# First adaLN norm of a two-layer streaming encoder: input blocks scaled in place, low halves on VectorE, square sums on TensorE

### Which function is being tuned?

```python
def _rmsnorm(x, g):
    y = x * lax.rsqrt(jnp.mean(x * x, axis=-1, keepdims=True) + EPS)
    return y * g

def _modulate(x, g, shift, scale):
    return _rmsnorm(x, g) * (1.0 + scale[:, None, :]) + shift[:, None, :]

c_act = silu(c)
mod = c_act @ ada_w[l] + ada_b[l]          # D x 6D, all layers
sh1, sc1, g1, sh2, sc2, g2 = split(mod, 6)
h = _modulate(x, norm1_g[l], sh1, sc1)
# layer 0: forgetting attention on h @ w_in, then x + g1 * y
# then the conv FFN; layer 1: sliding window attention with shared K/V, conv FFN; last norm
```

### What was edited?

- Square sums: TensorE multiplies each of the 8 squared blocks by the 1/D matrix and accumulates them in PSUM; VectorE's adds are gone.
- VectorE scales each X block in place by coefficient and root in one instruction; ScalarE makes the coefficient (scale * gain + gain) and writes the high half with the shift as bias; the full value `hfA` is no longer written. The low half is (X + shift) - high on VectorE, and GpSimd only splits weights.
- The first adaLN rows have ten places (5 pairs) instead of six.
- ScalarE's high halves of weight tiles 0 and 1 come behind the root instead of ahead of it.
- On SyncE's queue z_raw and weight tile 0 come ahead of the rows; the constants, formerly on ScalarE's queue, come last, behind the rows.

```diff
--- before.py
+++ after.py
@@ -120,7 +120,7 @@
 MODS = [(G_N1, M_SC1, M_SH1), (G_N2, M_SC2, M_SH2), (G_KV, M_KV + 8, M_KV),
         (G_N1 + 8, M_L1 + M_SC1, M_L1 + M_SH1), (G_N2 + 8, M_L1 + M_SC2, M_L1 + M_SH2)]
 ADA0 = 2 * KT
-ADA_RING = 6
+FIRST_ROWS = 5
 
 
 
@@ -265,9 +265,7 @@
         X = at("X", [P, KT, T], F32, 96)
         sqA = at("sqA", [P, 2, T], F32, 128)
         splE = at("splE", [P, 2, D], F32R, 168.5)
-        tnA = at("tnA", [P, 2, T], F32, 136)
-        ada_raw0 = at("ada_raw0", [P, ADA_RING, D], F32, 144)
-        hfA = at("hfA", [P, 2, T], F32, 176.5)
+        ada_raw0 = [at(f"ada_raw0_{i}", [P, 2, D], F32, kb) for i, kb in enumerate((144, 152, 160, 136, 176.5))]
         rstdA = at("rstdA", [P, T], F32, 184.75)
         zb = at("zb", [P, T], F32, 156.5)
         za = at("za", [P, T], F32, 160.5)
@@ -275,7 +273,6 @@
         lf = at("lf", [P, T], F32, 160.5)
         lf_sum = at("lf_sum", [P, T], F32, 176.5)
         z_raw = at("z_raw", [P, KT * NH], F32, 208.5)
-        ssA = at("ssA", [P, T], F32, 204.5)
         bias16 = at("bias16", [P, T], F32, 188.75)
         ones16 = at("ones16", [P, T], F32, 193)
         pad_s = at("pad_s", [P, T], F32, 197)
@@ -369,7 +366,7 @@
         w_loP, w_loD = sem("w_loP"), sem("w_loD")
         w_used = sem("w_used")
         z_in, z_hi, z_lo = sem("z_in"), sem("z_hi"), sem("z_lo")
-        sqA_done, ssA_done, sumA_ps = sem("sqA_done"), sem("ssA_done"), sem("sumA_ps")
+        sqA_done, sumA_ps, coefA = sem("sqA_done"), sem("sumA_ps"), sem("coefA")
         rtA, rsA = sem("rtA"), sem("rsA")
         tnA_done, hA_hi, hA_lo = sem("tnA_done"), sem("hA_hi"), sem("hA_lo")
         pj_ps, pj_hi, pj_lo = sem("pj_ps"), sem("pj_hi"), sem("pj_lo")
@@ -480,18 +477,21 @@
             xk = x_t.rearrange("k p s -> p k s")
             for j in range(4):
                 sp.dma_start(X[:, 2 * j:2 * j + 2], xk[:, 2 * j:2 * j + 2]).then_inc(x_in[j], 16)
+            sp.dma_start(z_raw[:], w_z).then_inc(z_in, 16)
+            load(0)
             for k in range(KT):
-                slot = 2 * k % ADA_RING
-                if 2 * k >= ADA_RING:
-                    sp.wait_ge(ada_step, 2 * k - ADA_RING + 2)
-                sp.dma_start(ada_raw0[:, slot:slot + 2],
+                if k >= FIRST_ROWS:
+                    sp.wait_ge(ada_step, 2 * (k - FIRST_ROWS) + 2)
+                sp.dma_start(ada_raw0[k % FIRST_ROWS][:],
                              ada_t[2 * k:2 * k + 2].rearrange("b p k -> p b k")).then_inc(ada0_in[k], 16)
-                if k == 0:
-                    sp.dma_start(z_raw[:], w_z).then_inc(z_in, 16)
-                    load(0)
-                    load(1)
-                elif k < 3:
+                if k < 2:
                     load(1 + k)
+                if k == 3:
+                    load(3)
+            for dst, src in ((id_f, ident), (bf_s, b_f), (sink_s, sinks), (conv_s, conv), (valid_s, valid)):
+                sp.dma_start(dst[:], src).then_inc(const_in, 16)
+            sp.dma_start(causal_f[0:QR], causal).then_inc(causal_in, 16)
+            sp.dma_start(pad_s[0:NH], pad).then_inc(gate_in, 16)
 
             ahead = T_ATT + 4 + AHEAD_A
             for t in range(4, ahead):
@@ -552,18 +552,8 @@
             pool.tensor_scalar(z_w[:, 0], z_raw[:], 1.0, 1.0, ALU.mult, ALU.mult).then_inc(z_hi, 1)
             pool.wait_ge(z_hi, 1)
             pool.tensor_tensor(z_w[:, 1], z_raw[:], z_w[:, 0].bitcast(F32), ALU.subtract).then_inc(z_lo, 1)
-            split(0)
-            split(1)
-            for k in range(KT):
-                if k == 1:
-                    split(2)
-                if k == 3:
-                    split(SPL_A)
-
-                pool.wait_ge(hA_hi, k + 1)
-                for q in QUARTERS:
-                    last = pool.tensor_tensor(H[:, k, 1, q], hfA[:, k % 2, q], H[:, k, 0, q].bitcast(F32), ALU.subtract)
-                last.then_inc(hA_lo, 1)
+            for t in range(SPL_A + 1):
+                split(t)
             for t in range(SPL_A + 1, T_Q_B):
                 if not low_on_dve(t) and not whole(t):
                     split(t)
@@ -593,10 +583,11 @@
 
 
             pe.wait_ge(set_done, 1)
-            pe.wait_ge(ssA_done, KT - 1)
-            for h in range(2):
-                last = pe.matmul(bank(h), mean_w[:], ssA[:, h * HALF:h * HALF + HALF], start=True, stop=True)
-            last.then_inc(sumA_ps, 1)
+            for k in range(KT):
+                pe.wait_ge(sqA_done, k + 1)
+                for h in range(2):
+                    last = pe.matmul(bank(h), mean_w[:], sqA[:, k % 2, h * HALF:h * HALF + HALF], start=k == 0, stop=k == KT - 1)
+                last.then_inc(sumA_ps, 1)
 
             def project(o, k):
 
@@ -900,34 +891,34 @@
             for k in range(KT):
                 act.wait_ge(x_in[k // 2], 16)
                 if k >= 2:
-                    act.wait_ge(ssA_done, max(1, k - 2))
+                    act.wait_ge(sumA_ps, k - 1)
                 A(sqA[:, k % 2], X[:, k], ACT.Square).then_inc(sqA_done, 1)
                 if k == 1:
                     act.wait_ge(c_in, 16)
                     A(cb[:], cb[:], ACT.Silu).then_inc(cact_done, 1)
             nc.scalar.preload_act_table_set(ROOT_TABLE)
-            w_high(0)
-            w_high(1)
             act.wait_ge(set_done, 1)
-            act.wait_ge(sumA_ps, 1)
+            act.wait_ge(sumA_ps, KT)
             A(rstdA[:], banks2(0), ACT.Ln, bias=eps_s[:]).then_inc(rtA, 1)
             act.wait_ge(rtA, 1)
             A(rstdA[:], rstdA[:], ACT.Exp, scale=-0.5).then_inc(rsA, 1)
+
+            def first_coefficient(k):
+                g = gain[:, G_N1 + k:G_N1 + k + 1]
+                act.wait_ge(ada_step, 2 * k + 1)
+                A(coef[:, k:k + 1], mods[:, M_SC1 + k:M_SC1 + k + 1], ACT.Identity, scale=g, bias=g).then_inc(coefA, 1)
+
+            act.wait_ge(mod_in, 32)
+            w_high(0)
+            first_coefficient(0)
+            w_high(1)
             for k in range(KT):
                 act.wait_ge(tnA_done, k + 1)
-                if k >= 2:
-                    act.wait_ge(hA_lo, k - 1)
-                a, b = coef[:, k:k + 1], mods[:, M_SH1 + k:M_SH1 + k + 1]
-                A(hfA[:, k % 2], tnA[:, k % 2], ACT.Identity, scale=a, bias=b)
-                A(H[:, k, 0], tnA[:, k % 2], ACT.Identity, scale=a, bias=b).then_inc(hA_hi, 1)
+                A(H[:, k, 0], X[:, k], ACT.Identity, bias=mods[:, M_SH1 + k:M_SH1 + k + 1]).then_inc(hA_hi, 1)
+                if k + 1 < KT:
+                    first_coefficient(k + 1)
                 if k in (0, 2):
                     w_high(2 + k // 2)
-                if k == 4:
-
-                    act.dma_start(causal_f[0:QR], causal).then_inc(causal_in, 16)
-                    for dst, src in ((id_f, ident), (bf_s, b_f), (sink_s, sinks), (conv_s, conv), (valid_s, valid)):
-                        act.dma_start(dst[:], src).then_inc(const_in, 16)
-                    act.dma_start(pad_s[0:NH], pad).then_inc(gate_in, 16)
             act.wait_ge(causal_in, 16)
             act.wait_ge(const_in, 16 * 5)
             A(causal_r[0:QR], causal_f[0:QR], ACT.Copy).then_inc(const_r, 1)
@@ -1205,12 +1196,6 @@
             V_.memset(one_s[:], 1.0)
             V_.memset(ones16[0:NH], 1.0)
             V_.memset(mean_w[:], 1.0 / D).then_inc(set_done, 1)
-            for k in range(1, KT):
-
-                dve.wait_ge(sqA_done, k + 1)
-                if k > 1:
-                    dve.wait_ge(ssA_done, k - 1)
-                V_.tensor_tensor(ssA[:], sqA[:, 0] if k == 1 else ssA[:], sqA[:, k % 2], ALU.add).then_inc(ssA_done, 1)
             dve.wait_ge(cact_done, 1)
             dve.wait_ge(mod_in, 32)
 
@@ -1248,19 +1233,27 @@
             def first_rows(k):
                 dve.wait_ge(ada0_in[k], 16)
                 for i in range(2):
-                    row_dot(ada_raw0[:, (2 * k + i) % ADA_RING], 2 * k + i)
-                dve.wait_ge(ada_step, 2 * k + 1)
-                V_.scalar_tensor_tensor(coef[:, k:k + 1], mods[:, M_SC1 + k:M_SC1 + k + 1], 1.0,
-                                        gain[:, G_N1 + k:G_N1 + k + 1], ALU.add, ALU.mult)
-
+                    row_dot(ada_raw0[k % FIRST_ROWS][:, i], 2 * k + i)
+
+            def first_scaled(k):
+                dve.wait_ge(coefA, k + 1)
+                V_.scalar_tensor_tensor(X[:, k], X[:, k], coef[:, k:k + 1], rstdA[:], ALU.mult, ALU.mult).then_inc(tnA_done, 1)
+
+            def first_low(k):
+                dve.wait_ge(hA_hi, k + 1)
+                V_.scalar_tensor_tensor(H[:, k, 1], X[:, k], mods[:, M_SH1 + k:M_SH1 + k + 1], H[:, k, 0].bitcast(F32),
+                                        ALU.add, ALU.subtract).then_inc(hA_lo, 1)
+
+            first_rows(0)
+            dve.wait_ge(rsA, 1)
             for k in range(KT):
-                first_rows(k)
+                first_scaled(k)
                 if k == 0:
-                    dve.wait_ge(rsA, 1)
-                if k >= 2:
```

(8 more changed lines are left out.)

### Where does the old version spend its time?

How to read it: one execution, slowest core, us unless ns; L and a number is a source line. 1 busy time by engine, 2 the same in 40 slices (tenths; PEclk the granted TensorE clock), 3 DMA queues, 4 the chain that set the end, 5 groups by cost and what they waited for, 6 DMA issues and landing times.

```text
span 867.1 us, 14736 instructions; the slowest of 8 cores (857.2 to 867.1 us)
## 1 busy us (share of the span) xinstructions
PE 756.7 (87%) x5565; PEld 699.3 (81%) x5565; DVE 567.0 (65%) x1159; ACT 412.4 (48%) x790; POOL 398.3 (46%) x479
## 2 busy tenths in 40 slices
PE   0358988999899989997897999998997989999996
PEld 0135877798789877986786999998997978899996
DVE  3891767887788777867635988889575264444411
ACT  5623355555456544664454755556354552433201
POOL 0997644207420742025982999999884000000000
PEclk9678999999999999998798999999998999999998
DMA  8762235666565655527642678888997775499700
GB/s 287 284 187 77 70 135 177 181 192 197 193 201 187 197 175 183 167 84 199 214 145 75 194 239 268 266 270 270 336 330 248 245 251 166 141 331 329 249 1 25
DMA packets 49741, 172.67 MB, mean 199 GB/s; under 512 B 5906, under 2 KB 8338, under 8 KB 49544
## 3 DMA queue, kind: packets, MB, share of 16 engines
q1 hardware_dynamic: 41600, 145.84, 51.6%
q10 hardware_dynamic: 8072, 25.90, 9.5%
HBM read 171.13 MB, written 0.59 MB: 198 GB/s over the span
## 4 chain that ended last, share of the span: by engine, by line
PE 61%; DVE 15%; DMA 6%; POOL 6%; ACT 6%; issue 5%; SPq 0%; ACTq 0%; DVEq 0%; POOLq 0%
PE banks L583 58%; DMA ada_raw<-in_ada_t 4%; POOL H L565 2%; DVE ada_raw L1230 2%; PE banks L668 2%; DMA X<-in_x_t 2%; DVE banks L1306 2%; POOL splA L547 2%; ACT PB L1181 1%; DVE Q L1286 1%; DVE K L1291 1%; DVE PT L1326 1%; POOL splA L543 1%; POOL splE L547 1%; ACT Pr L976 1%
## 5 line engine op out<-in xcount | busy, mean ns | idle before, releaser
L547 POOL TENSOR_TENSOR splB<-rawB,splB 128x256 fp32r<-128x256 f32 x236 | 218.5, 962 | 28.2 <-ACT splB L894 27.6
L1230 DVE CUSTOM_DVE_ANT_0 ada_raw<-ada_raw,cb,modb 128x1024 f32<-128x1024 f32 x112 | 161.7, 1449 | 34.4 <-DMA ada_raw<-in_ada_t 34.2
L583 PE MATMUL banks<-H,splA 128*128 128x512 f32 (+1 forms) x576 | 129.8, 371 | 0.0
L543 POOL TENSOR_SCALAR splA<-rawA 128x256 fp32r<-128x256 f32 x80 | 42.7, 558 | 185.6 <-PE banks L583 185.3
L583 PE MATMUL banks<-H,splB 128*128 128x258 f32 x936 | 115.9, 286 | 5.3 <-DVE H L1436 4.5
L583 PEld LDWEIGHTS banks<-H,splB 128*128 128x128 f32 x936 | 114.5, 192 | 6.3 <-DVE H L1436 4.9
L583 PEld LDWEIGHTS banks<-H,splA 128*128 128x128 f32 x576 | 95.9, 196 | 15.9 <-issue 1.2
L894 ACT ACTIVATE splB<-rawB 128x1024 fp32r<-128x1024 f32 x66 | 68.4, 1052 | 67.9 <-DVE mods L1230 50.8
L976 ACT ACTIVATE Pr<-banks,nm 86x1024 f32<-86x1024 f32 (+1 forms) x48 | 51.8, 1080 | 97.8 <-DVE nm L1308 97.8
L583 PE MATMUL banks<-splA,H 128*128 128x256 f32 x672 | 90.9, 286 | 3.9 <-DVE V L1296 2.0
L583 PEld LDWEIGHTS banks<-splA,H 128*128 128x128 f32 x672 | 84.2, 191 | 6.3 <-DVE V L1296 2.4
(11 more groups left out here) (142 smaller groups left out, 1193.8 us busy)
## 6 DMA issues: line engine op xcount, KB each, us to landing
rawC<-in_w_stream SPq DMA_DIRECT2D x82, 512.0 KB, 6.8
rawB<-in_w_stream SPq DMA_DIRECT2D x78, 512.0 KB, 8.1
ada_raw<-in_ada_t SPq DMA_DIRECT2D x65, 512.0 KB, 4.3
ada_raw<-in_ada_t ACTq DMA_DIRECT2D x31, 512.0 KB, 7.5
rawA<-in_w_stream SPq DMA_DIRECT2D x24, 512.0 KB, 4.9
ada_raw<-in_ada_t SPq DMA_DIRECT2D x8, 1024.0 KB, 8.0
bias<-scratch_f ACTq DMA_DIRECT2D x16, 512.0 KB, 4.5
X<-in_x_t SPq DMA_DIRECT2D x4, 1024.0 KB, 12.3
```

Of the source, the lines that this page charges most:

```text
L543: last = pool.tensor_scalar(to[:, 0, q], raw[:, q], 1.0, 1.0, ALU.mult, ALU.mult)
L547: last = pool.tensor_tensor(to[:, 1, q], raw[:, q], to[:, 0, q].bitcast(F32), ALU.subtract)
L583: last = pe.matmul(dst, stat, mov, start=start, stop=stop)
L1230: V_.tensor_tensor_reduce(raw, raw, cb[:], 1.0, modb[:, b:b + 1], ALU.mult, ALU.add, mods[:, b:b + 1]).then_inc(ada_step, 1)
```

### How long did it take before?

| | us |
|---|---|
| median of 3 runs | 867.56 (867.14 to 868.7) |
| profiled execution, slowest core | 868.97, span 867.1 |
| spans of the cores | 857.2 to 867.1 |
| PE busy | 756.7 (87%) |
| DVE busy | 567.0 (65%) |
| ACT busy | 412.4 (48%) |
| POOL busy | 398.3 (46%) |
| HBM read | 171.13 MB, 198 GB/s over the span |

### What happened to the run time?

The kernel now needs 1.1% less time.

The kernel after takes 859.41 us (median), the kernel before 867.56 us; the ratio is 0.9887, with a 95% interval of 0.9858 to 0.9915. The change makes the kernel faster by 1.1%. The forecast was slower, 873.0 us. Their times are compared with the kernel before on that chip alone.

What follows compares the result with a forecast made beforehand. The square sum on TensorE delays the root, then VectorE sets the stage, ending near 89 us; TensorE's last work makes 92.3 instead of 86.0 us. Less overlaps, +5.4 us gives 873.0 us, range 867.5 to 879.0.

Steps and rivals of the forecast that it cites:

- the price of the square sum on TensorE: In the first stage, eight blocks at 3.46 us take 27.7 us, so the sum ends at 37.6 instead of 26.8 us.
- The second sign: Later matmuls with 258 columns took up to 485 ns a record, the same pace, so the clock was not slow.
- The time from the first scaling to the end of the stage: VectorE scales first at about 41.3 us and ends near 89 us; TensorE's work ends at 92.3 instead of 86.0 us.
- a whole block of TensorE: At the stage's end, TensorE's work of 3.5 us a block follows the last low, making 92.3 us.
- the seven row pairs: On VectorE in the stage, seven pairs of rows at 2.8 us, down from 3.4 us each, some 21.5 us.
- the eight scalings and eight lows: On VectorE in the stage, eight scalings and eight lows at 1.25 us take 20 us.
- the 0.9 that I had taken off for overlaps: A little taken off the stage's later end for overlaps, leaving +5.4 us.
- The stall of VectorE on rows: In the first stage, later GpSimd split and third weight load delay the third pair of rows: an estimated 3.5 us.
- the rest shifts whole: Behind the first stage, what follows hangs on TensorE's and VectorE's results and shifts whole.
- the counter-case that I had named: Square matmuls pipeline at half price, root near 28 us, VectorE ends near 78 us: about 863 us; faster given 0.10.

### Why was the prediction wrong: a matmul price read at half pace, on a chain that GpSimd had set?

**The main cause of the outcome.** The kernel got faster because the low halves of the eight input blocks left GpSimd. GpSimd was busy without a gap from the root to its last low at 80.7 us of a stage that ended at 86.1 us, and these lows took 33.8 us of its time; on VectorE they take 11.2 us. The gain is smaller than that, since VectorE then sets the stage at 4.8 us a block. With the lows alone moved to VectorE in the kernel before, the first instruction behind the stage came at 76.2 instead of 86.6 us, and the time at a ratio of 0.9874 (0.9816 to 0.9933); the whole change brought that instruction to 78.0 us and the time to 0.9887 (0.9858 to 0.9915). Put back on GpSimd with the rest of the change in place, the stage ended at 90.7 us and the time was 905.06 us beside 902.32 us of the kernel before on the same chip.

**The step that failed: the price of the square sum on TensorE.** I took 3.46 us for the two matmuls of a block, eight times, 27.7 us, and had the root 10.8 us later. The eight take 16.0 us on the average of the cores, the root ends at 30.0 instead of 29.9 us. With this part alone in the kernel before, the time was 902.31 us beside 902.32 us on the same chip. The second sign was the 485 ns for 258 columns of a later matmul: I compared durations of records. These overlap: in the kernel after the median duration is 592 ns where passes start 430 ns apart, so a duration is not a price. The kernel before had a better witness, the weight loads of these matmuls, in its view of the tile mean_w (ns, min/median/max):

```profile
L711 PEld LDWEIGHTS banks<-ss,mean_w x8: 186/188/189, 456.2 to 860.1; 128*128 128x128 f32 x8
...
L598 PEld LDWEIGHTS banks<-ssA,mean_w x4: 288/332/338, 23.3 to 25.2; 128*128 128x128 f32 x4
```

The same 128x128 load takes 188 ns in the later stages and 332 ns in the first sum: a ratio of 1.8, a slow TensorE seen without any clock column.

**The time from the first scaling to the end of the stage.** I forecast 41.3 to 92.3 us, 51.0 us; on the slowest core it was 31.85 to 78.93 us, 47.1 us. The mechanism, VectorE as the engine that sets the stage, with two row dots, a scaling and a low for each block, was right. Two terms were too large and one too small. Behind the last low I added a whole block of TensorE, 3.5 us; but the forget gate's matmuls, which the next VectorE instruction waits for, stand first in a block, and it starts 1.0 us after the low. I had read the last 17.3 us of the kernel before as five blocks of TensorE; they are four blocks and the first 1.0 us of the fifth, and the first of the four took 6.0 us, since its matmuls ran at a granted clock of 0.50 to 0.52. And the seven row pairs took 19.0 us, not 21.5, since a pair costs 2.4 us, not 2.8, once GpSimd rests. Against that, the eight scalings and eight lows took 21.7 us, not 20, as those beside GpSimd took 1.6 to 1.8 us each: VectorE's total came near (46.1 us from the first scaling to the last low, forecast 47.7) in part because two errors had opposite signs. Of the 13.6 us between 873.0 and 859.4 us, 9.5 are the earlier first scaling and 3.9 these terms, less the 0.9 that I had taken off for overlaps; the 1.1 us left lie behind the stage and in the spread of cores and runs. (The first scaling gives 9.5 us and not the 10.7 of the averages because on this core the first square started 2.6 us later, and the root ended 1.4 us later, than on the slowest core of the kernel before.)

**The stall of VectorE on rows was right.** I had said that ScalarE's first weight high behind the root would delay GpSimd's split, hence the third weight load and the third pair of rows in the queue behind it, and cost 3.5 us. It was 2.9 us on the slowest core, 1.6 on the average; with that one instruction ahead of the root again the wait fell to 0.3 us and the stage ended 2.7 us earlier, at 75.3 us. Only 1.2 of these 2.7 us are the wait; another 0.9 us come from the first coefficient, and with it the first scaling, no longer standing behind that weight high on ScalarE.

**That the rest shifts whole was right.** The lead is 8.6 us at the end of the stage and 9.1 us at the last residual. And the counter-case that I had named (square matmuls at half their price, root near 28 us, VectorE done near 78 us, 863 us) came nearest to what happened: root at 30.0 us, VectorE done at 77.9 us on the slowest core, 859.4 us. Its reason, that the matmuls pipeline, was not the one found, which is the clock; and its 863 us kept the whole block of TensorE at the end. I gave "faster" only 0.10.

**What I weighed too little.** The chain of waits before the change was GpSimd's from 33.4 to 68.7 us of a stage of 86 us, and the change took two thirds of its work there. Against that stood one term, from two matmuls. How the work was shared: the Trainium skill, GPSIMD Engine Reference, Key points, says that VectorE is about twice as fast in elementwise work and that the two share their SBUF interfaces. The trace agrees: four pieces of 256 columns took GpSimd 2.77 us with VectorE nearly idle, and VectorE does 1,024 columns in 1.27 us, a factor of 2.2; as the two worked here, often side by side, a low took GpSimd 33.8 / 8 = 4.2 us and VectorE 1.4 us, a factor of three, and VectorE's row dot fell from 1.72 us (mean) to 1.42 us when GpSimd had less to do.

### What carries over to other kernels?

Before an engine's price is multiplied, look at what the engine did before the sample: the first passes of a rested TensorE cost twice as much here (0.85 and 0.43 us), and the duration of an equal weight load elsewhere in the trace (332 and 188 ns) shows it where the clock column has no record behind its 1.00. Take the pace from the distance of starts, not from durations. When the chain of waits of a stage belongs to one engine for most of its length, moving most of that engine's work to a faster one is the first term of the sum. The next thing to look for is work that feeds a queue and now comes later; here that was a weight split that frees the place for a load.

### What did the runs show of the hardware?

- The granted clock column read 1.00 from the start of the kernel after although TensorE's passes went at 0.85 us and then at 0.43 us; the change of pace came behind the first four to six passes, by core. The trace's first record of the clock, at the full level, begins within 0.3 us of that change on all eight cores (13.9 to 17.8 us); ahead of it the column shows 1.00 without a record.
- GpSimd and VectorE slow each other: a row dot of 1,024 columns takes 1.28 us alone and 1.75 us beside GpSimd's subtractions, a one-column coefficient 0.15 and 0.67 us; GpSimd's four pieces of 256 columns take 2.77 us alone and 5.5 to 6.7 us beside VectorE. Not every instruction of VectorE pays: in the kernel before the multiply of a block by the root took 1.21 us in five of eight blocks with GpSimd at work beside it, and 1.22 us with GpSimd done.
